# The chunk matrices of a DeltaNet layer as products of 64x64 tiles

## The chip, the cores and the metric
One Trainium2 chip, all 8 NeuronCores, each with its own 64 rows of the 512-row sequence. The metric is device microseconds of the slowest core. All arithmetic is fp32; where it says fp32r, an operand is split into a high and a low part by hand.

## The reference, cut to what matters
One encoder layer: an input projection feeds (A) a bidirectional gated DeltaNet of 8 heads with head size 128 and (B) windowed attention; then an output projection, a cross-attention into 256 memory tokens, a SwiGLU FFN and a final norm. The change is all in A. For every head, the sequence is cut into 8 chunks of C = 64 rows:

```python
g = cumsum(g.reshape(B, H, N, C), -1)
decay = exp(where(tril, g[..., :, None] - g[..., None, :], -inf))   # C x C for each chunk
m = where(tril_strict, einsum('bhncd,bhnsd->bhncs', k * beta, k) * decay, 0)
t_mat = triangular_solve(eye + m, eye)                              # (I + m)^-1, C x C
u = t_mat @ v_beta;  w = t_mat @ (k_beta * exp(g))
a_intra = einsum('bhncd,bhnsd->bhncs', q, k) * decay
# scan over the chunks: v_new = u - w S; o = q S + a v_new; S = S * gl + k^T v_new
```

All these matrices are 64 x 64, one for each chunk, and there is nothing between one chunk and the next but the state S.

## The kernel before, in words
Each core computes the keys and values of the whole sequence for all heads. It takes the eight chunks in pairs: chunk 2c sits on partitions 0 to 63, chunk 2c+1 on partitions 64 to 127. A chunk matrix is kept as one of two 64x64 blocks on the diagonal of a 128x128 tile, with zeros beside them, and four such tiles (TILES = 4) fill 512 columns: `A` (K K^T with decay and beta), `T` (the transposed inverse as it grows), `Yt`, `Z` (the inverse), `E` and `Es` (decays), `cg`. The masks in the constants (`C_INCL`, `C_AFTER`, `C_LEVEL`) have the same layout.

The loop `for i in range(H + 1)` runs over the heads and once more (i = 8) for the core's own chunk of all heads in the backward direction. Each engine walks the same list `events(i)` of 24 slots and picks what is its own, so the order on every engine is written out by hand. In an iteration are interleaved:
- the stages of head i: conv taps (`tap`, DVE, L991), `silu`, `decay` (PE L641 into bank 4, ACT exp L804, POOL L1145 and L1149), `sq`/`kn` (norms), `tr` (transposes of k and v L655 and L659, K K^T L660, DVE `A` L1004, POOL starts `Z` L1161 and L1162), `kq` L665, `tt` (transpose of `Z` on PE, L673, copied to `T` by ACT L848);
- five levels of the inverse: `y` (PE L681: four products A x T, then DVE `Yt` L1016 with a mask), and `xt` (PE L687: Z x Yt, which DVE subtracts from `T` at L1020; PE L688: Yt x Z, subtracted from `Z` at L1022). Each of the three is a call of `four`, that is four products of 128x128 by 128x128, and each writes one bank of PSUM (4, 5, 6);
- the scan of head i-1, one step in a slot: `r` (PE L692, DVE `zb` L1026), `u` (PE L700, Z by `zb`, ACT `nb` L852), `sn` (PE L706, DVE `St` L1038 to L1052), all in bank 7. `zb` has two buffers, of which one half of the partitions is written and the other is zero;
- the projection of head i+1 (`dn`, PE L552 to L579, by `FILL_SLOTS` two to a slot in slots 0 to 12 and one in each `y` slot after that). Its weights are split by ACT (L527) and DVE or POOL (L534). i = 7 has the projections z and q in their place (L544, L545), i = 8 has `q` and `skv` (L751 to L753).

PE takes its instructions in order. A `matmul` of fp32 operands is two pairs LDWEIGHTS and MATMUL in the trace, one of fp32r operands or a transpose is one pair. After the loop, `own_events` uses the last `Z` and `ATb` (`ub` L1296, `ob` L1308), and output projection, cross-attention and FFN follow.

Of the kernel before, what the change touches and what calls it, by code (L numbers as in the profile page):

```python
# [22 lines left out]
ALU = mybir.AluOpType  # L23
# [36 lines left out]
C_INCLF = C_INCL + 5 * P  # L60
C_AFTER = C_INCLF + P
C_LEVEL = C_AFTER + 5 * P
C_ID = C_LEVEL + LEVELS * P
# [77 lines left out]
def constants(core):  # L141
# [7 lines left out]
    cst = np.zeros((P, N_CST), np.float32)  # L149
    for t in range(TILES):  # L150
        for half in range(2):
            cols = slice(half * OWN, (half + 1) * OWN)
            at = lambda base: slice(base + t * P + half * OWN, base + t * P + (half + 1) * OWN)
            cst[:, at(C_INCL)] = incl[fwd[2 * t + half]][:, cols]
            cst[:, at(C_AFTER)] = after[fwd[2 * t + half]][:, cols]
            cst[half * OWN:(half + 1) * OWN, C_DF + t] = fwd[2 * t + half]
            cst[half * OWN:(half + 1) * OWN, C_NZT + t] = 2 * t + half != CORES - 1 - core or core == 0
    cst[:, C_INCL + 4 * P:C_INCL + 5 * P] = incl[False]
    cst[:, C_INCLF:C_INCLF + P] = incl[True]
    cst[:, C_AFTER + 4 * P:C_AFTER + 5 * P] = after[False]  # L160
    for lv in range(LEVELS):
        s = 1 << lv
        cst[:, C_LEVEL + lv * P:C_LEVEL + (lv + 1) * P] = (r // (2 * s) == c // (2 * s)) & (r // s != c // s)
# [199 lines left out]
def build(nc, a, out):  # L363
# [109 lines left out]
    over = lambda m, n=TILES: m.unsqueeze(1).to_broadcast([P, n, P])  # L473
    quad = lambda t: t.rearrange("p (c n) -> p c n", c=TILES)
# [6 lines left out]
    def incl_of(i):  # L481
        return cst[:, C_INCL:C_INCL + TILES * P].rearrange("p (c n) -> p c n", c=TILES) if i < H \
            else over(col(C_INCL + 4 * P))

    def after_of(i):
        return cst[:, C_AFTER:C_AFTER + TILES * P].rearrange("p (c n) -> p c n", c=TILES) if i < H \
            else over(col(C_AFTER + 4 * P))

# [70 lines left out]
    def tensor_dn(pe):  # L559
# [40 lines left out]
        for i in range(H + 1):  # L600
            par = i % 2
            kT = B["kT"][:, par, :] if i < H else B["kown"][:, :, :].rearrange("p h t -> p (h t)")
            Z = B["Z"][:, par]
# [6 lines left out]
            for kind, e in events(i):  # L610
# [10 lines left out]
                elif kind == "gsum":  # L621
                    pe.wait_ge(*once("g_done"))
                    c0 = GT * 32
                    for t in range(GT):
                        m = col(C_INCL + t * P) if t < OWN_F else col(C_INCLF)
                        pe.matmul(ps[6][:, c0 + t * H:c0 + (t + 1) * H], m, B["g"][:, t, :], start=True, stop=True)
                    c0 += GT * H
                    for t in range(TILES):
                        pe.matmul(ps[6][:, c0 + t * H:c0 + (t + 1) * H], col(C_AFTER + t * P), B["g"][:, t, :],
                                  start=True, stop=True)  # L630
# [5 lines left out]
                elif kind == "decay":  # L636
# [3 lines left out]
                    m = incl_of(i)  # L640
                    four(4, lambda o, c: pe.matmul(o, B["cg"][:, c, :], m[:, c, :], start=True, stop=True)).then_inc(S("decay"), 1)  # L641
# [8 lines left out]
                elif kind == "tr":  # L650
# [5 lines left out]
                    else:  # L656
# [3 lines left out]
                    four(6, lambda o, c: pe.matmul(o, kT[:, c * P:(c + 1) * P], kT[:, c * P:(c + 1) * P],  # L660
                                                   start=True, stop=True)).then_inc(S("kk"), 1)
                elif kind == "kq":
                    if i < H:
                        pe.wait_ge(S("kd"), i + 1)
                        pe.matmul(ps[4][:, 0:OWN], kT[:, T - P:T], B["qown"][:, i, :], start=True, stop=True).then_inc(S("kq"), 1)  # L665
                    else:
                        q = B["qown"][:, :, :].rearrange("p h t -> p (h t)")
                        four(4, lambda o, c: pe.matmul(o, kT[:, c * P:(c + 1) * P], q[:, c * P:(c + 1) * P],
                                                       start=True, stop=True)).then_inc(S("kq"), 1)
# [609 lines left out]
    def tensor_post(pe):  # L1279
        for kind, e in own_events():  # L1280
# [21 lines left out]
            elif kind == "ob":  # L1302
                pe.wait_ge(S("new8"), e + 1)
                pe.wait_ge(S("at"), H + 1)
                if e:
                    pe.wait_ge(S("osb"), e)
# [590 lines left out]
```

## Time and profile before
| | |
|---|---|
| median of 3 runs | 1218.02 us (1212.81 to 1219.33) |
| profiled execution | 1214.8 us, the span of its slowest core (0) is 1212.7 us |
| spans of the 8 cores in it | 1193.8 to 1212.7 us |
| PE busy, slowest core | 1038.3 us, 86% |
| DVE, ACT, POOL busy | 839.4, 636.2, 175.1 us |
| head loop, i = 0 to 8 | from about 93 to 620 us of the span |

Times are counted from the start of the span on core 0. "Granted clock" is the part of TensorE's full clock that it got. In a row of matmuls the time from start to start is what one costs; the duration of a record is longer, as matmuls overlap. A line such as `x8 ... 1.06` spans from the first start to the last end of eight.

### The profile page before, as it was taken

Reading aid. Unit: us, or ns where it says so; the run is one execution under the profiler, and the core shown is the slowest. Engines: PE = TensorE matmul, PEld = TensorE weight load, DVE = VectorE, ACT = ScalarE, POOL = GpSimd, SP = SyncE. Lnnn points to the kernel's source line nnn. Section 1 sums busy time; section 2 is a strip of 40 time slices with the busy share of each in tenths; the row PEclk is TensorE's granted clock in tenths of the full one; section 3 lists DMA queues with packets and bytes.
Section 4 is the critical chain, followed back from the end, with each engine's and each line's share of the span. In section 5 each row is a group of like instructions: output and inputs, shape, how many; then the busy total and the mean of one; then the engine's idle time right before and its main releaser. Section 6 shows DMA issues by size and latency. Waiting matters only on the chain.

```text
span 1212.7 us, 13929 instructions; the slowest of 8 cores (1193.8 to 1212.7 us)
## 1 busy us (share of the span) xinstructions
PE 1038.3 (86%) x5080; PEld 800.0 (66%) x5080; DVE 839.4 (69%) x1143; ACT 636.2 (52%) x899; POOL 175.1 (14%) x237
## 2 busy tenths in 40 slices
PE   4889898989898997787999887889888889888886
PEld 3678787878787876576987744546555546555463
DVE  6763747565665757687566587588888797777967
ACT  5532242333424142656144576587776677666766
POOL 5422222231313220302170000000000000000000
PEclk9767789999999999798999898798998898888988
DMA  9422021211112114777324599779999999999993
GB/s 274 134 66 65 26 66 53 66 53 52 54 52 79 45 52 130 236 216 216 115 88 148 153 334 308 265 245 331 338 335 330 335 329 333 334 336 337 326 333 113
DMA packets 66770, 233.46 MB, mean 193 GB/s; under 512 B 9296, under 2 KB 9552, under 8 KB 65360
## 3 DMA queue, kind: packets, MB, share of 16 engines
q1 hardware_dynamic: 66704, 232.59, 59.5%
q8 instruction: 40, 0.66, 0.2%
q14 instruction: 26, 0.21, 0.1%
HBM read 232.04 MB, written 0.52 MB: 192 GB/s over the span
## 4 chain that ended last, share of the span: by engine, by line
PE 45%; DVE 19%; ACT 13%; DMA 13%; issue 8%; SPq 1%; POOL 1%; ACTq 0%; DVEq 0%; POOLq 0%
DVE w_lo L534 8%; ACT w_hi L527 7%; PE ps L544 5%; PE ps L545 4%; DMA w_more<-w_g 4%; DMA w_raw<-w_g 4%; PE ps L552 4%; PE ps L553 3%; PE ps L555 3%; PE ps L687 3%; PE ps L1467 3%; PE ps L681 3%; PE ps L688 3%; DMA w_raw<-w_qm 2%; DMA w_raw<-w_dn 2%
## 5 line engine op out<-in xcount | busy, mean ns | idle before, releaser
L534 DVE TENSOR_TENSOR w_lo<-w_raw,w_hi 128x1024 fp32r<-128x1024 f32 (+1 forms) x242 | 286.1, 1196 | 126.5 <-ACT w_hi L527 124.8
L527 ACT ACTIVATE w_hi<-w_raw 128x1024 fp32r<-128x1024 f32 (+1 forms) x256 | 254.9, 1002 | 117.9 <-PE ps L579 47.9
L534 DVE TENSOR_TENSOR w_lo<-w_more,w_hi 128x1024 fp32r<-128x1024 f32 x176 | 210.3, 1223 | 25.8 <-ACT w_hi L527 24.3
L527 ACT ACTIVATE w_hi<-w_more 128x1024 fp32r<-128x1024 f32 x176 | 184.9, 1058 | 44.8 <-PE ps L545 27.8
L544 PE MATMUL ps<-w_hi,np 128*128 128x512 f32 x368 | 173.1, 471 | 25.9 <-DVE w_lo L534 22.7
L545 PE MATMUL ps<-w_lo,np 128*128 128x512 f32 x368 | 154.8, 421 | 0.0
L552 PE MATMUL ps<-xhl,w_hi 128*128 128x512 f32 x256 | 122.9, 480 | 25.8 <-DVE w_lo L534 21.8
L544 PEld LDWEIGHTS ps<-w_hi,np 128*128 128x128 f32 x368 | 76.3, 207 | 96.6 <-DVE w_lo L534 71.9
L553 PE MATMUL ps<-xhl,w_hi 128*128 128x512 f32 x256 | 107.7, 421 | 0.0
L555 PE MATMUL ps<-xhl,w_lo 128*128 128x512 f32 x256 | 107.6, 420 | 0.0
L544 PE MATMUL ps<-w_hi,hp 128*128 128x512 f32 x176 | 79.5, 452 | 6.0 <-DVE w_lo L534 4.5
L545 PEld LDWEIGHTS ps<-w_lo,np 128*128 128x128 f32 x368 | 76.2, 207 | 11.8 <-issue 0.5
L852 ACT ACTIVATE nb<-ps,beta 128x128 f32<-128x128 f32 x56 | 20.3, 362 | 109.8 <-PE ps L700 109.3
L552 PEld LDWEIGHTS ps<-xhl,w_hi 128*128 128x128 f32 x256 | 53.6, 209 | 33.1 <-issue 23.4
L545 PE MATMUL ps<-w_lo,hp 128*128 128x512 f32 x176 | 70.4, 400 | 0.0
L544 PEld LDWEIGHTS ps<-w_hi,hp 128*128 128x128 f32 x176 | 33.7, 191 | 44.3 <-DVE w_lo L534 35.1
L555 PEld LDWEIGHTS ps<-xhl,w_lo 128*128 128x128 f32 x256 | 53.0, 207 | 12.1
L553 PEld LDWEIGHTS ps<-xhl,w_hi 128*128 128x128 f32 x256 | 53.7, 210 | 4.5
L700 PE MATMUL ps<-zb,Z 128*128 128x128 f32 x128 | 29.5, 314 | 29.3 <-DVE zb L1026 18.9
L688 PE MATMUL ps<-Z,Yt 128*128 128x128 f32 x360 | 49.7, 283 | 0.1
L681 PE MATMUL ps<-T,A 128*128 128x128 f32 x360 | 49.5, 283 | 0.1
L688 PEld LDWEIGHTS ps<-Z,Yt 128*128 128x128 f32 x360 | 45.0, 197 | 1.2 <-DVE Yt L1016 0.3
(343 smaller groups left out, 1905.8 us busy)
## 6 DMA issues: line engine op xcount, KB each, us to landing
w_more<-w_g SPq DMA_DIRECT2D x54, 512.0 KB, 15.9
w_more<-w_down SPq DMA_DIRECT2D x52, 512.0 KB, 14.3
w_raw<-w_dn SPq DMA_DIRECT2D x64, 384.0 KB, 3.1
w_more<-w_up SPq DMA_DIRECT2D x46, 512.0 KB, 18.1
w_raw<-w_up SPq DMA_DIRECT2D x42, 512.0 KB, 17.9
w_raw<-w_down SPq DMA_DIRECT2D x36, 512.0 KB, 14.8
w_raw<-w_g SPq DMA_DIRECT2D x34, 512.0 KB, 15.7
w_raw<-w_z SPq DMA_DIRECT2D x16, 512.0 KB, 5.5
```

The costliest lines, as they stand in the source:

```text
L527: act.activation(w_hi[:, n % R_W, 0:wide(n)], raw_tile(n), ACT.Copy).then_inc(S("hi_done"), 1)
L534: engine.tensor_tensor(w_lo[:, n % R_W, 0:wide(n)], raw_tile(n), w_hi[:, n % R_W, 0:wide(n)].bitcast(F32), ALU.subtract).then_inc(lo_done( ...
L544: pe.matmul(ps[bank][:, :], x_own, parts[0][:, c0:c0 + 512], start=start, stop=False)
L545: return pe.matmul(ps[bank][:, :], x_own, parts[1][:, c0:c0 + 512], start=False, stop=stop)
L552: pe.matmul(o, wh, h_, start=start and clears, stop=False, skip_group_check=skip)
L553: pe.matmul(o, wh, l_, start=False, stop=False, skip_group_check=skip)
L555: ins = pe.matmul(o, wl, h_, start=False, stop=stop, skip_group_check=skip)
L681: four(4, lambda o, c: pe.matmul(o, B["A"][:, c, :], B["T"][:, c, :], start=True, stop=True)).then_inc(S("y"), 1)
L687: four(5, lambda o, c: pe.matmul(o, Z[:, c, :], B["Yt"][:, c, :], start=True, stop=True)).then_inc(S("t"), 1)
L688: four(6, lambda o, c: pe.matmul(o, B["Yt"][:, c, :], Z[:, c, :], start=True, stop=True)).then_inc(S("x"), 1)
L700: pe.matmul(ps[7][:, P:2 * P], B["Z"][:, hp, e // 2, :], B["zb"][:, e % 2, :], start=True, stop=True)\
L1467: ins = pe.matmul(ps[7][:, (4 * i + c) * OWN:(4 * i + c + 1) * OWN], src[:, c * P:(c + 1) * P], ii, start=True, stop=True)
```

## The change
A chunk matrix is kept as 64 columns, the even chunk's on partitions 0 to 63 and the odd one's on 64 to 127, so that four pairs fill 256 columns and there are no zero blocks. Every product of such matrices is two: rows 0 to 63 of both operands into partitions 0 to 63 of PSUM, and rows 64 to 127 into 64 to 127 (64 rows and 64 columns of the array each). `four` of 128x128 becomes `eight` of 64x64. K K^T has 128 rows and 64 columns in each of its eight. The transpose of `Z` becomes a product with the identity. `u` multiplies the one half that counts. Elementwise work on DVE, ACT and POOL is on 256 columns, and the constants have 1,088 columns less.

```diff
+    half_rows = [slice(k * OWN, (k + 1) * OWN) for k in range(2)]
+    def blocks_of(t):
+        return t.rearrange("p c n -> p (c n)")[:, 0:TILES * OWN].rearrange("p (c n) -> p c n", c=TILES)
+    A, Tm, Yt, E, Es, cg = (blocks_of(B[name][:, :, :]) for name in ("A", "T", "Yt", "E", "Es", "cg"))
+            def eight(bank, f):
+                for c in range(TILES):
+                    for half, rows in enumerate(half_rows):
+                        ins = f(ps[bank][rows, c * OWN:(c + 1) * OWN], c, half, rows)
+                return ins
+            def products(bank, left, right):
+                return eight(bank, lambda o, c, half, rows: pe.matmul(o, left[rows, c, :], right[rows, c, :], start=True, stop=True))
...
-                    four(4, lambda o, c: pe.matmul(o, B["cg"][:, c, :], m[:, c, :], start=True, stop=True)).then_inc(S("decay"), 1)
+                    products(4, cg, incl_of(i)).then_inc(S("decay"), 1)
...
-                    four(6, lambda o, c: pe.matmul(o, kT[:, c * P:(c + 1) * P], kT[:, c * P:(c + 1) * P],
-                                                   start=True, stop=True)).then_inc(S("kk"), 1)
+                    chunk = lambda c, half: slice((2 * c + half) * OWN, (2 * c + half + 1) * OWN)
+                    eight(6, lambda o, c, half, rows: pe.matmul(o, kT[:, chunk(c, half)], kT[:, chunk(c, half)],
+                                                                start=True, stop=True)).then_inc(S("kk"), 1)
...
-                    four(5, lambda o, c: pe.transpose(o, Z[:, c, :], ident)).then_inc(S("tt"), 1)
+                    products(5, Z, over(ii)).then_inc(S("tt"), 1)
...
-                    four(4, lambda o, c: pe.matmul(o, B["A"][:, c, :], B["T"][:, c, :], start=True, stop=True)).then_inc(S("y"), 1)
+                    products(4, A, Tm).then_inc(S("y"), 1)
...
-                        four(5, lambda o, c: pe.matmul(o, Z[:, c, :], B["Yt"][:, c, :], start=True, stop=True)).then_inc(S("t"), 1)
-                    four(6, lambda o, c: pe.matmul(o, B["Yt"][:, c, :], Z[:, c, :], start=True, stop=True)).then_inc(S("x"), 1)
+                        products(5, Z, Yt).then_inc(S("t"), 1)
+                    products(6, Yt, Z).then_inc(S("x"), 1)
...
-                    pe.matmul(ps[7][:, P:2 * P], B["Z"][:, hp, e // 2, :], B["zb"][:, e % 2, :], start=True, stop=True)\
+                    rows = half_rows[e % 2]
+                    pe.matmul(ps[7][rows, P:2 * P], Z_of(hp)[rows, e // 2, :], B["zb"][rows, e % 2, :], start=True, stop=True)\
...
-                    dve.tensor_tensor(B["Yt"][:, :, :], quad(ps[4][:, :]), over(col(C_LEVEL + e * P)), ALU.mult).then_inc(S("yev"), 1)
+                    dve.tensor_tensor(Yt, quad(ps[4]), over(col(C_LEVEL + e * OWN, OWN)), ALU.mult).then_inc(S("yev"), 1)
...
+        after(pool_own, pool, pool.memset(B["newf"][0:OWN, :, :], 0.0))
```

In the same way: the ten small products of `gsum` (L626, L629) become twenty of 64 rows; `kq` writes only partitions 64 to 127; `ub` and `ob` have two products with 64 rows for one each; ACT L852 and DVE L1010 work on 64 partitions; the zeros that POOL wrote into `zb` at the start go into `nb`, and half of `newf` is zeroed once, after the first `halos`.

## Rows read from the trace of the kernel before
**Rows 1.** The page: busy time of the engines; PE's busy tenths and clock in slices.
```profile
PE 1038.3 (86%) x5080; PEld 800.0 (66%) x5080; DVE 839.4 (69%) x1143; ACT 636.2 (52%) x899; POOL 175.1 (14%) x237
...
PEclk9767789999999999798999898798998898888988
```
**Rows 2.** Windows, one for each head: length, busy time (instructions), clock, DMA share, GB/s.
```profile
core 0: us, PE busy (x) PEld busy (x) DVE busy (x) ACT busy (x) POOL busy (x), PEclk, DMA share, GB/s
...
214.20:269.30 55.10, 49.67 (x320) 43.38 (x319) 34.02 (x66) 19.67 (x37) 13.46 (x22) 1.00 0.19 58
269.30:324.40 55.10, 51.04 (x319) 44.54 (x318) 33.96 (x66) 19.63 (x37) 13.48 (x22) 0.97 0.19 58
324.40:379.50 55.10, 49.69 (x319) 43.36 (x318) 33.99 (x66) 19.65 (x37) 13.46 (x22) 1.00 0.19 58
```
**Rows 3.** Chain that ended last, 324.4 to 379.5: start, length, what.
```profile
341.04 0.89 PE ps L681 x8
...
343.07 0.89 PE ps L687 x8
343.97 0.89 PE ps L688 x8
...
353.60 0.35 DVE St L1040
...
354.53 0.61 DVE Yt L1016
...
366.62 1.75 DVE qown L991
```
**Rows 4.** Groups by line in 324.4 to 379.5: busy, mean ns | idle before.
```profile
L681 PE MATMUL ps<-T,A 128*128 128x128 f32 x40 | 5.4, 278 | 0.0
L688 PE MATMUL ps<-Z,Yt 128*128 128x128 f32 x40 | 5.4, 278 | 0.0
...
L687 PE MATMUL ps<-Yt,Z 128*128 128x128 f32 x32 | 4.4, 282 | 0.1
...
L700 PE MATMUL ps<-zb,Z 128*128 128x128 f32 x16 | 3.5, 303 | 3.0 <-DVE zb L1026 2.6 <-DVE zb L1031 0.4
L1016 DVE TENSOR_TENSOR Yt<-ps,cst 128x512 f32<-128x512 f32 x5 | 3.4, 688 | 0.9 <-PE ps L681 0.9
```
**Rows 5.** Timeline of PE near 391.5: start, length, instruction.
```profile
391.66 0.33 PE L665 MATMUL ps<-qown,kT 128*128 128x64 f32 x2
391.80 0.48 PE L552 MATMUL ps<-xhl,w_hi 128*128 128x512 f32 x1
```
**Rows 6.** Timeline and one line's view (ns min/median/max): loads with 64 rows.
```profile
730.90 0.32 PEld L1211 LDWEIGHTS ps<-cst,h 64*128 64x128 f32 x4 [0.76 <-DVE h L1258]
...
L1211 PEld LDWEIGHTS ps<-cst,h x32: 134/138/140, 730.9 to 796.3; 64*128 64x128 f32 x32
```
**Rows 7.** Timeline: products of 128 rows, then of 64, then of 128.
```profile
673.67 0.58 PE L1376 MATMUL ps<-vs,pT 128*128 128x128 f32 x2
...
673.88 0.18 PEld L1376 LDWEIGHTS ps<-vs,pT 64*128 64x128 f32 x1
...
673.99 0.18 PEld L1376 LDWEIGHTS ps<-vs,pT 64*128 64x128 f32 x1
...
674.09 0.27 PE L1376 MATMUL ps<-vs,pT 64*128 64x128 f32 x1
674.29 0.14 PEld L1365 LDWEIGHTS ps<-cst,p 128*128 128x128 f32 x1
```
**Rows 8.** Timeline of weight loads near 24.4: 128, 64, 32 and 128 columns.
```profile
24.24 0.19 PEld L579 LDWEIGHTS ps<-xq,w_lo 128*128 128x128 f32 x1
24.35 0.14 PEld L596 LDWEIGHTS ps<-xhl,wghl 128*64 128x64 f32 x1
24.41 0.11 PEld L597 LDWEIGHTS ps<-xhl,wghl 128*32 128x32 f32 x1
```
**Rows 9.** Groups by line, whole span: elementwise work of 256 and 512 columns.
```profile
L1711 DVE TENSOR_TENSOR hid<-gT,ps 128x256 f32<-128x256 f32 x11 | 4.6, 422 | 42.2 <-ACT gT L1592 42.2
...
L1161 POOL TENSOR_TENSOR Z<-A,cst 128x512 f32<-128x512 f32 x9 | 12.4, 1375 | 28.8 <-DVE A L1004 28.8
```
**Rows 10.** DMA issues: KB each, us to landing.
```profile
cst<-cst SPq DMA_DIRECT2D x1, 1559.5 KB, 22.5
```
**Rows 11.** Windows, two stretches of different clock in the head loop (columns as rows 2).
```profile
186.00:314.90 128.90, 115.28 (x741) 100.49 (x741) 82.00 (x156) 43.63 (x81) 33.34 (x59) 1.00 0.18 55
314.90:318.30 3.40, 3.40 (x11) 2.83 (x10) 3.27 (x9) 0.85 (x1) 0.00 (x0) 0.50 0.13 44
```

More of the change, by code:

```diff
@@ L59 @@
 C_INCL = 0
[L60 to L63, printed above, removed]
+C_INCLF = C_INCL + 5 * OWN
+C_AFTER = C_INCLF + OWN
+C_LEVEL = C_AFTER + 5 * OWN
+C_ID = C_LEVEL + LEVELS * OWN
 C_ONE = C_ID + P
@@ L664, in tensor_dn @@
                         pe.wait_ge(S("kd"), i + 1)
-                        pe.matmul(ps[4][:, 0:OWN], kT[:, T - P:T], B["qown"][:, i, :], start=True, stop=True).then_inc(S("kq"), 1)
-                    else:
-                        q = B["qown"][:, :, :].rearrange("p h t -> p (h t)")
-                        four(4, lambda o, c: pe.matmul(o, kT[:, c * P:(c + 1) * P], q[:, c * P:(c + 1) * P],
-                                                       start=True, stop=True)).then_inc(S("kq"), 1)
+                        pe.matmul(ps[4][OWN:P, 0:OWN], kT[:, T - OWN:T], B["qown"][:, i, :], start=True, stop=True)\
+                            .then_inc(S("kq"), 1)
+                    else:
+                        eight(4, lambda o, c, half, rows: pe.matmul(o, kT[:, chunk(c, half)], B["qown"][:, 2 * c + half, :],
+                                                                    start=True, stop=True)).then_inc(S("kq"), 1)
                 elif kind == "tt":
@@ L847, in scalar_dn @@
                     act.wait_ge(S("y"), 5 * i)
[L848 removed]
+                    act.activation(Tm, quad(ps[5]), ACT.Copy).then_inc(S("t0"), 1)
                 elif kind == "u":
                     act.wait_ge(S("u"), 8 * h + e + 1)
[L851 to L852 removed]
+                    rows = half_rows[e % 2]
+                    dst = B["nb"][rows, e % 2, :] if e < 7 else B["newf"][rows, h, :]
+                    act.activation(dst, ps[7][rows, P:2 * P], ACT.Copy, scale=B["beta"][rows, e // 2, h:h + 1]).then_inc(S("new"), 1)
                 elif kind == "xs":
@@ L1189, in build @@
     msq, macc = B["A"], B["T"]
-    half_rows = [slice(k * OWN, (k + 1) * OWN) for k in range(2)]
     quarter = lambda b: slice(b * 512, (b + 1) * 512)
@@ L1295, in tensor_post @@
                     pe.wait_ge(S("new8"), e)
-                pe.matmul(ps[6][:, e * DH:(e + 1) * DH], B["Z"][:, H % 2, e, :], z8[:, e, :], start=True, stop=True)\
-                    .then_inc(S("ub"), 1)
+                for rows in half_rows:
+                    ins = pe.matmul(ps[6][rows, e * DH:(e + 1) * DH], Z_of(H % 2)[rows, e, :], z8[rows, e, :], start=True, stop=True)
+                ins.then_inc(S("ub"), 1)
             elif kind == "qs":
@@ L1306, in tensor_post @@
                     pe.wait_ge(S("osb"), e)
+                for k, rows in enumerate(half_rows):
+                    o = ps[7][rows, e * DH:(e + 1) * DH]
+                    pe.matmul(o, ATb[rows, e, :], new8[rows, e, :], start=True, stop=False, skip_group_check=True)
                 o = ps[7][:, e * DH:(e + 1) * DH]
-                pe.matmul(o, B["ATb"][:, e, :], new8[:, e, :], start=True, stop=False, skip_group_check=True)
                 for k in range(2):
```

78 lines of the change are left out of this document (38 added, 40 removed).

## The prediction
> **What bounds the kernel now.** I read the page first. PE is busy for 86% of the span, and the clock row shows that it mostly had nine tenths or more of its full clock [rows 1]. Then one window for each head: the middle heads take 55.1 us each, alike to the last digit, with PE busy for some 50 us and DVE for 34 [rows 2] and a DMA share of 0.19. So in the head loop, where all of the change is, the order on PE is what counts, not the transfer of weights.
>
> Then the chain of waits of one head. It has three parts. From 333 to 359 us it lies on PE nearly without a break: groups of eight records (four fp32 products) at 0.89 us, one behind the other [rows 3]. Once in that part it leaves PE for about 2.1 us, through evictions and the scan's state update, `St` at 353.60 and `Yt` at 354.53. From 360 to 378 it lies on DVE's conv taps (a `qown` tap of 1.75 us is the longest piece) and on ACT, and from 327 to 333 on the norms. In the last two parts PE has a little room. In the first it has none: L681, L687 and L688 sat idle for 0.0, 0.1 and 0.0 us [rows 4].
>
> **The products.** In a head of 55.1 us L681, L687 and L688 have 40 + 32 + 40 = 112 records, that is 14 groups of four products, and 5.4 + 4.4 + 5.4 = 15.2 us busy with overlaps counted in [rows 4]; start to start a group is 0.89 us (from 343.07 to 343.97) [rows 3], 0.111 us a record. `decay` and K K^T are two more groups of that size. After the change a group has 16 records of 64 columns with 64-column weights. What such a record costs alone: at L665, with 64 moving columns, two records span 0.33 us [rows 5] and one lasts about 0.275 (the mean of an fp32 record is 0.278 [rows 4]), so the second starts 0.055 after the first; the weight load of 64 columns keeps the next load waiting 0.06 us, from 24.35 to 24.41 [rows 8]; four loads with 64 rows at L1211 start 0.06 apart, (0.32 - 0.138) / 3 [rows 6]. So if the two diagonal places take turns, a group costs 16 x 0.055 to 0.06 = 0.88 to 0.96 us, nothing less than now. If the product at partitions 0 to 63 and that at 64 to 127 run beside each other, it is half, 0.44 to 0.48. No row of this trace has two products in different rows of the array close together. The bounds are 0.44 and 0.96; I take 0.47, since the two share neither rows nor columns nor partitions of PSUM, and keep both ends. Then 16 groups save 16 x (0.89 - 0.47) = 6.7 us a head on PE, of which some 15 groups are on the chain: 6.3 us. `tt` was four transposes in 0.44 us (four records); it becomes 16 records, 0.47 or 0.9: 0 to +0.5.
>
> **The switches.** The change also puts products of 64 rows between products of 128 rows, and the trace shows what that costs. At L1376 the last 128-row record starts at 673.67; the first load with 64 rows only at 673.88, and the load after it at 673.99 [rows 7]. Undisturbed, loads and products follow at 0.11. So the first 64-row product streams at about 673.98, 0.31 after its predecessor instead of 0.11: 0.20 lost. Back again it is the same: 674.09 to a load at 674.29, 0.20 before even the load can start. In the new kernel a 64-column load costs 0.05 less than 0.11 on the way in, and a 64-column record is shorter to wait for on the way out, so I take 0.17 + 0.17 = 0.35 us for a round trip; bounds 0.1 and 0.45. Weight loads of other widths show no such hole (0.11 and 0.06 apart [rows 8]), so K K^T and `kq`, with all 128 rows, are priced without one, bound +0.4 us a head.
>
> How many round trips: from the order of the events, a middle head has 14 runs of 64-row work on PE: `u` alone four times, `decay`, `u` + `tt`, `y1`, `xt1` + `u` + `y2`, `xt2`, `y3`, `u` + `xt3`, `y4`, `xt4` + `u` + `y5`, `xt5`. Head 0 has 9 with `gsum`, i = 7 and 8 have 16 each: 125 in all, some 44 us of PE if nothing hides them. In a middle head 8 lie in the part that PE bounds, and `decay` ends the chain: 9 x 0.35 = +3.2 us. The `u` runs in slots 0 to 9 lie beside the DVE taps and cost little: +0.2.
>
> The Trainium skill says the same of switches: in "TensorEngine Tiling (Array Packing)", section "Key Properties", changing the tiling mode drains TensorE, while tiles of one mode work in parallel. By the first half alone the head would be dearer by the sum above; by both it is the forecast. The drain agrees with rows 7; that tiles run in parallel is shown by no row here.
>
> **Evictions.** `Yt`, `T`, `Z` and `A` on DVE are 15 operations a head at 688 ns [rows 4]; one of 128x256 with an operand in PSUM takes 422 [rows 9]: 0.27 us less each, 4 us a head of DVE, most of it beside PE. On the chain are two or three: -0.6 us. DVE's weight split and the scan's `zb` come a little earlier, and PE waited 3.0 us a head at L700 [rows 4]; I count -0.2. With the shorter products the levels come closer to the limit of their own chain (product, `Yt`, product, `T`, next product): 2 x (0.47 + 0.2 to the end of the last record) + 2 x 0.45 = 2.2 us, against a level of about 4.1 now and 3.3 after (4.1 - 3 x 0.42 + about 1.4 runs x 0.35); so PE stays the later one, but with `St` or a weight split between them on DVE some levels will wait. I give back +0.6 us a head for it. POOL's two operations on `Z`, 1.38 us each [rows 9], become some 0.7 each; in i = 7 they are on the chain, about -2 us once, elsewhere fills hide them. ACT's exp and copy are behind fills as well.
>
> **Small edits.** `gsum`: twice the records with half the load width, 0. Constants: 1,088 columns x 128 x 4 bytes = 544 KB less of 1559.5 KB [rows 10]; the weights queue behind it on SP while the start waits for transfers: 0 to -3 us, I take -1. Zeroing half of `newf`: about 1 us of POOL, while it waits for `g_done` anyway; if not hidden, +1 once. `ub` and `ob`: 8 round trips after the loop, but two or four on a chain of ACT and DVE: +1.
>
> **The sum.** Head: -6.3 (products) + 3.2 and 0.2 (switches) - 0.6 and -0.2 (evictions) + 0.6 (levels) = -3.1 us. Seven middle heads -22; head 0 and i = 8 have the same 16 groups, head 0 with fewer runs and at a lower clock, i = 8 with 16 runs: -4 and -3; POOL in i = 7 -2, constants -1, tail +1. Together -31 us against 1214.8: 1184. The median of the runs shown is 1218.0, 3 above the profiled execution, so as a median 1187. What comes after the loop has the same work and moves forward as a whole.
>
> **Rivals.** *The two places take turns* (slower). If PE takes the two diagonal places one after the other, a group stays at 0.88 to 0.96 us: the -6.3 becomes +0.3, `tt` adds 0.5, and the drains stay: 0.3 + 0.5 + 3.2 + 0.2 - 0.6 - 0.2 = +3.4 us a head, some +24 to +30 over nine iterations: 1243. It decides from a group cost of about 0.68 us (where 15 groups save just what 9 drains cost). For it: no row shows concurrency, both places write one bank of PSUM, each fp32 product is two records in a row on one place, and PE starts matmuls in order. Against it: their rows, columns and partitions are disjoint. The Trainium skill has a rule for it: "TensorEngine Tiling (Array Packing)", "Gotcha 1: PSUM Pressure", has different row tiles unable to use one PSUM bank at the same time. No row here bears on it; if it holds for disjoint partitions too, this rival is the outcome.
>
> *The gain is eaten* (about the same). Products run together but the level chain, DVE's taps and the scan take over: -3.1 turns into about 0, or the drain is 0.45. In the part with the taps nothing can be won. Also a less busy PE may be granted half clock more often: the loop had 3.4 us at 0.50 (1.2 GHz), behind 129 us at 1.00 (2.4 GHz) [rows 11], and each such stretch costs about 1.7 us; three more in the heads cost 5. Time 1210 to 1218.
>
> *More than forecast.* A round trip at 0.15 instead of 0.35 and 0.44 a group give -5 us a head: 1170.
>
> **How the numbers follow.** Forecast with the upside 0.56 (own range 1170 to 1203), turns 0.30 (1225 to 1252), eaten 0.14. What a measurement can tell from no change is about 0.5%, 6 us: 1212 to 1224 is "same". From the first, nearly all is faster; from the third, half is; from turns, a tenth is same. Faster 0.58, same 0.13, slower 0.29. Leaving out the far half of the slow rival and the far end of the upside, the range is 1170 to 1240.
>
> **What would show it.** Right: the four L681 products as 16 records within about 0.65 us from first start to last end (1.06 now); loads at 64 rows 0.15 to 0.2 us behind the last 128-row record; middle heads of about 52 us; DVE `Yt` at 420 ns. Wrong: 16 records in 0.9 us or more, records alternating at 0.055, heads above 57 us. If the drains are not to be seen, the heads fall to 49. A clock row with more slices at 7 or lower in the loop would speak for the eaten gain.

## The result, and the profile after
The changed kernel takes 1178.62 us (median of 4 runs, 1173.52 to 1219.86) against 1216.65 for the kernel before (4 runs, 1212.81 to 1219.33): ratio 0.9676, 95% interval 0.9611 to 0.974. Its profiled execution took 1173.52 us, with a span of 1171.7 us on core 4. The forecast was 1187 in a range of 1170 to 1240. Its longest run, 1219.86 us, is in a slower state, in which the cores of one die show a granted clock of 0.78 to 0.79 instead of 0.94; the ratios in this document leave such runs out, the medians of microseconds do not. On a second chip, where all the experiments ran, the ratio is 0.9759 (0.9742 to 0.9776): 1178.57 against 1206.99. The kernel before is 10 us faster there; "Before again" below is about that.

The page, the lines that answer to [rows 1]:

```profile
PE 994.7 (85%) x6384; PEld 726.8 (62%) x6384; DVE 804.2 (69%) x1143; ACT 636.2 (54%) x899; POOL 150.4 (13%) x238
...
PEclk9979899999999997989999997889998989888989
```

PE has 1,304 more records and 44 us less busy time; DVE has 35 us less. At the start the clock digits are 9979 where they were 9767.

Windows of the middle heads on core 4 (columns as in [rows 2]):

```profile
144.00:195.90 51.90, 46.58 (x459) 37.63 (x459) 30.05 (x66) 19.63 (x36) 10.83 (x22) 1.00 0.20 62
195.90:247.90 52.00, 46.67 (x459) 37.75 (x460) 30.15 (x66) 19.68 (x37) 10.82 (x22) 1.00 0.20 62
247.90:300.30 52.40, 48.26 (x459) 38.97 (x459) 30.12 (x66) 19.61 (x36) 10.72 (x22) 0.97 0.20 61
```

A head takes 52.0 us instead of 55.1, with 3 us less of PE and 4 us less of DVE in it.

The timeline of PE around one `y` group, first the products, then the weight loads (start, length, engine, line):

```profile
264.81 0.38 PE L729 MATMUL ps<-nb,kd 128*128 128x128 f32 x2
265.12 0.68 PE L623 MATMUL ps<-T,A 64*64 64x64 f32 x16
265.73 0.50 PE L561 MATMUL ps<-xhl,w_hi 128*128 128x512 f32 x1
...
264.81 0.19 PEld L729 LDWEIGHTS ps<-nb,kd 128*128 128x128 f32 x1
265.12 0.54 PEld L623 LDWEIGHTS ps<-T,A 64*64 64x64 f32 x16
265.73 0.19 PEld L561 LDWEIGHTS ps<-xhl,w_hi 128*128 128x128 f32 x1
```

Sixteen records fit in 0.68 us; eight took 1.06. Record by record, the trace has these starts of MATMULs at L623, one for each diagonal place:

```
265.119 265.126 | 265.226 265.233 | 265.284 265.291 | ... | 265.576 265.583
```

The two places start 7 ns apart, pair by pair. The first two pairs are 0.10 us apart, the others 0.058. That is 0.46 us from the first start to the last. The last record of L729 (128 rows) started at 264.92, so the first load with 64 rows is 0.20 behind it. The load of L561 at 265.73 is 0.15 behind the last record with 64 rows. Both holes have the size of those in [rows 7], where the array changes between 128 and 64 rows; such a hole is called a drain here.

The chain that ended last, 195.9 to 247.9 (start, length, what):

```profile
205.69 0.62 PE ps L682 x16
...
213.26 0.61 PE ps L623 x16
...
215.21 1.08 PE ps L623 x32
...
216.93 0.85 ACT w_hi L536
...
217.81 0.40 DVE w_lo L543
...
218.68 0.35 DVE St L1064
...
219.41 0.34 DVE T L1044
...
219.79 0.68 PE ps L623 x16
...
235.26 1.75 DVE qown L1015
```

It has the same parts as in [rows 3]. In the part of the levels it lies on PE and leaves it once, from 216.52 to 219.79: through a weight split on ACT and DVE, the scan's `St` and the eviction of `T`. That is 3.3 us, where the kernel before left PE for 2.2 (352.98 to 355.19). From K K^T to the DVE work behind the last `y` the chain took 25.3 us before (333.96 to 359.23) and takes 22.1 now (205.69 to 227.83), so this part holds all of the 3.1 us. Two groups one behind the other (x32) take 1.08 us, so the second adds some 0.46 to the 0.61 or 0.62 of the first. The 1.75 us tap on DVE has not changed.

Groups by line in the same head (busy, mean ns | idle before), which answer to [rows 4]:

```profile
L623 PE MATMUL ps<-T,A 64*64 64x64 f32 x80 | 3.4, 224 | 0.2 <-DVE T L1044 0.2
...
L1040 DVE TENSOR_TENSOR Yt<-ps,cst 128x256 f32<-128x256 f32 x5 | 2.1, 420 | 0.5 <-PE ps L623 0.5
...
L1185 POOL TENSOR_TENSOR Z<-A,cst 128x256 f32<-128x256 f32 x1 | 0.7, 729 | 1.5 <-DVE A L1028 1.5
```

The 40 records of L681, 5.4 us busy, are now 80 in 3.4 us, and PE sat idle for 0.2 us before them where it had been 0.0. `Yt` takes 420 ns instead of 688. POOL's operation on `Z` takes 0.73 us instead of 1.38.

### The profile page after: what moved, and what is told of

It is laid out like the page before. It is cut to its first block, busy times and chain, and to the rows that moved or that the text cites. A ratio compares the mean times of both kernels' runs of the same rounds, so it can differ in the third digit from the quotient of the medians.

```text
span 1171.7 us, 16539 instructions; the slowest of 8 cores (1156.7 to 1171.7 us)
## 1 busy us (share of the span) xinstructions
PE 994.7 (85%) x6384; PEld 726.8 (62%) x6384; DVE 804.2 (69%) x1143; ACT 636.2 (54%) x899; POOL 150.4 (13%) x238
## 4 chain that ended last, share of the span: by engine, by line
PE 42%; DVE 21%; ACT 14%; DMA 14%; issue 8%; SPq 1%; POOL 0%; ACTq 0%; DVEq 0%; POOLq 0%
DVE w_lo L543 9%; ACT w_hi L536 7%; PE ps L553 6%; PE ps L623 6%; PE ps L554 5%; PE ps L561 5%; DMA w_raw<-w_g 4%; DMA w_more<-w_g 4%; PE ps L562 3%; PE ps L564 3%; PE ps L1492 3%; DMA w_raw<-w_dn 2%; DMA w_more<-w_qm 2%; DVE kT L1015 2%; DMA w_more<-w_out 2%
## 5 line engine op out<-in xcount | busy, mean ns | idle before, releaser
L561 PE MATMUL ps<-xhl,w_hi 128*128 128x512 f32 x256 | 121.5, 475 | 28.2 <-DVE w_lo L543 23.5
L562 PE MATMUL ps<-xhl,w_hi 128*128 128x512 f32 x256 | 105.1, 410 | 0.0
L564 PE MATMUL ps<-xhl,w_lo 128*128 128x512 f32 x256 | 104.4, 408 | 0.0
L561 PEld LDWEIGHTS ps<-xhl,w_hi 128*128 128x128 f32 x256 | 50.8, 198 | 44.9 <-issue 30.3
L876 ACT ACTIVATE nb<-ps,beta 64x128 f32<-64x128 f32 x56 | 20.3, 362 | 97.3 <-PE ps L723 96.8
L562 PEld LDWEIGHTS ps<-xhl,w_hi 128*128 128x128 f32 x256 | 51.1, 200 | 4.4
L723 PE MATMUL ps<-zb,Z 64*64 64x128 f32 x128 | 27.4, 295 | 27.0 <-DVE zb L1050 16.0
L1492 PE MATMUL ps<-cst,gsb 128*128 128x64 f32 x88 | 16.3, 347 | 27.5 <-DVE usb L1731 27.5
L1050 DVE SCALAR_TENSOR_TENSOR zb<-ps,neg,vt 64x128 f32<-64x128 f32 x56 | 19.6, 349 | 28.4 <-PE ps L714 28.0
L553 PE MATMUL ps<-w_hi,yp 128*128 128x512 f32 x64 | 29.2, 456 | 9.8 <-DVE w_lo L543 6.6
```

The costliest lines, as they stand in the source:

```text
L553: pe.matmul(ps[bank][:, :], x_own, parts[0][:, c0:c0 + 512], start=start, stop=False)
L561: pe.matmul(o, wh, h_, start=start and clears, stop=False, skip_group_check=skip)
L562: pe.matmul(o, wh, l_, start=False, stop=False, skip_group_check=skip)
L564: ins = pe.matmul(o, wl, h_, start=False, stop=stop, skip_group_check=skip)
L723: pe.matmul(ps[7][rows, P:2 * P], Z_of(hp)[rows, e // 2, :], B["zb"][rows, e % 2, :], start=True, stop=True)\
L876: act.activation(dst, ps[7][rows, P:2 * P], ACT.Copy, scale=B["beta"][rows, e // 2, h:h + 1]).then_inc(S("new"), 1)
```

## Where the time went, segment by segment
A head is measured here as the time from the start of its `exp` of the decays (ACT L804, L827 after) to that of the next head, in the profiled execution, as the median over the eight cores. "Start" is what precedes the first of these; i = 8 ends at the first weight load of the products behind the loop (L1290, L1312 after).

| kernel | ratio to before (95%) | start | head 0 | i = 2 | i = 3 | i = 6 | i = 7 | i = 8 |
|---|---|---|---|---|---|---|---|---|
| before, first chip | | 93.4 | 62.2 | 55.1 | 55.1 | 59.4 | 62.4 | 58.9 |
| after, first chip | 0.9676 (0.9611-0.974) | 88.1 | 54.8 | 51.9 | 52.4 | 56.3 | 59.2 | 54.3 |
| before, second chip | (1 run) | 91.9 | 59.4 | 55.1 | 55.1 | 59.4 | 62.3 | 58.2 |
| after, second chip | 0.9759 (0.9742-0.9776) | 88.5 | 54.4 | 51.9 | 52.2 | 56.3 | 59.2 | 54.3 |
| halves apart | 1.0026 (1.0009-1.0043) | 89.4 | 57.7 | 55.3 | 55.5 | 59.5 | 60.3 | 59.1 |
| more switches | 0.9871 (0.9842-0.9899) | 88.9 | 57.2 | 54.4 | 54.0 | 58.1 | 57.8 | 55.9 |
| wide evictions | 0.9843 (0.9822-0.9864) | 86.6 | 56.8 | 53.1 | 52.9 | 57.1 | 60.8 | 55.0 |
| constants padded | 0.9758 (0.9735-0.9781) | 89.9 | 54.7 | 52.0 | 52.4 | 56.3 | 59.2 | 54.8 |
| u of 128 rows | 0.9832 (0.9789-0.9876) | 87.1 | 54.4 | 53.4 | 52.6 | 57.0 | 58.3 | 55.3 |
| y before scan | 0.9868 (0.985-0.9886) | 88.8 | 54.8 | 54.1 | 53.7 | 58.0 | 60.1 | 55.1 |
| both | 0.9894 (0.9878-0.991) | 86.4 | 54.4 | 54.3 | 54.2 | 58.6 | 59.1 | 55.6 |
| narrow evictions, on before | 0.9959 (0.9942-0.9977) | 91.8 | 58.1 | 54.7 | 54.8 | 58.5 | 61.4 | 57.7 |
| kq whole | 0.9725 (0.9707-0.9744) | 86.8 | 54.3 | 51.7 | 51.7 | 56.0 | 57.2 | 54.7 |
| kq whole, decay by u | 0.9707 (0.9686-0.9727) | 86.2 | 56.4 | 51.3 | 51.3 | 54.9 | 56.9 | 56.4 |

(In the last row the `exp` itself moved, so its head 0 and i = 8 are cut at another place.) From the end of i = 8 to the end of the span, before and after take 594.7 and 594.0 us on the second chip. The whole spans there differ by 32 us in the median of the cores (1200.5 and 1168.4), but by 28 in the slowest core, which the metric goes by (1206.0 and 1177.8). The start varies by up to 2 us between kernels that do the same there, so the heads carry the readings. A difference of heads below is the mean over i = 1 to 6 on the second chip.

## Experiments

**The changed kernel again, beside the others.**


> The changed kernel once more, unedited, on the same chip as the next three, to have their difference to it. On the chip of the first experiments the kernel before took 1206, not 1217 us. Theory A (the change is worth what it saves a head, some 3.1 us in each of nine iterations and 2 us at the start, whatever the clock does): ratio 0.974 to 0.978. Theory B (a tenth of the full clock more in the first 180 us is part of the change, through PE's lower load): ratio 0.965 to 0.97 again.


It took 1178.57 us against 1206.99, with a middle head of 52 us. The change is worth 28 us here, 2.4% (theory A).

**Halves apart.** All four products of the even chunks, then all four of the odd ones.
```diff
-                for c in range(TILES):
-                    for half, rows in enumerate(half_rows):
+                for half, rows in enumerate(half_rows):
+                    for c in range(TILES):
```


> The changed kernel, but each group of eight products has its four of partitions 0 to 63 first and its four of partitions 64 to 127 behind them. Theory A (the gain is that two neighbouring products, one at either diagonal place, run beside each other; only neighbours can, since PE starts products in order): a group of 16 records goes from 0.46 back to some 0.9 us, 15 groups a head lose 0.44 each, a middle head goes from 52.0 to about 58.5 us, and the time from 1178.6 to about 1235, slower than the kernel before. Theory B (PE takes whatever place is free from its queue, or a record of 64 columns is simply cheaper than it seemed): groups stay within 0.1 us of 0.46, heads at 52 us, time within 0.5% of 1178.6.


1209.26 us against 1206.21: the whole gain is gone, from the order of the same products alone. (`eight` also makes K K^T, whose order changes with the rest.) PE on core 0 (timeline):

```profile
277.50 0.38 PE L729 MATMUL ps<-nb,kd 128*128 128x128 f32 x2
277.81 0.96 PE L623 MATMUL ps<-T,A 64*64 64x64 f32 x16
278.71 0.50 PE L561 MATMUL ps<-xhl,w_hi 128*128 128x512 f32 x1
```

0.96 us from first start to last end instead of 0.68, and 0.74 from start to start. The single records tell why; which place one belongs to is read here from the order and the even spacing. Place 1's eight start from 277.813 to 278.270. Place 2's first starts at 278.101, while three of place 1's eight are still to come, and its last at 278.557. So neither theory had it whole: PE does start a product of the other place ahead of earlier instructions, but in this order only for the last three of eight records. The changed kernel shows such overtaking by line: a `u` of one place has records at 221.442 and 221.602 (L723), and the group behind it in the program starts at 221.455 and 221.562 (L623), ahead of the second. Of the two orders that were run, only the alternating one has the two places side by side all through a group; how far apart two products may stand was not tried.

The run also checks the point at which the slow rival decides. At 0.74 us a group the forecast's sum gives 15 x (0.74 - 0.89) + 3.2 + 0.2 - 0.6 - 0.2 + 0.6 = +0.9 us a head; measured is +0.2 (55.3 against 55.1) in most heads and +0.4 in the mean of six. A second group behind a first costs less than 0.74: in the chain of core 6 such a pair (x32) takes 1.47 us and one alone 0.89, so the second adds 0.58. Alternation is worth 3.3 us a head. 15 groups at 0.28 would be 4.2; between the first `y` and the DVE work behind the last one this chain never leaves PE, where that of the changed kernel leaves it for 3.3 us, so a part of what PE gains turns into waiting.

**More switches.** In i = 0 to 6, five weight passes of the fill are split by one lone product of 64x64.
```diff
+        if between:
+            between()
...
+        def lone():
+            pe.matmul(ps[3][0:OWN, 0:OWN], cst[0:OWN, C_ID:C_ID + OWN], cst[0:OWN, C_ID:C_ID + OWN], start=True, stop=True)
...
-            ins = pass_all(pe, parts, (1 + j) * DH, [(ps[j][:, :], xh[:, k, :], xl[:, k, :], True)], st, sp_)
+            ins = pass_all(pe, parts, (1 + j) * DH, [(ps[j][:, :], xh[:, k, :], xl[:, k, :], True)], st, sp_,
+                           between=lone if h > 0 and e % (2 * KD) >= 2 * KD - 5 else None)
```


> The changed kernel with one extra product of 64 rows, 64 columns and 64 moving columns (cst by cst, into a bank that nobody reads) between the second and third product of each projection event in the last five slots that have one, for heads 1 to 7: five more round trips between 128 and 64 rows an iteration, 35 in all, four of the five in the part that PE bounds. Theory A (each way costs about 0.17 to 0.2 us at which PE does nothing): 0.11 us for two records and 0.35 for the round trip, 4 x 0.46 = +1.8 us for each of the first seven iterations, +13 us. Theory B (the drain shows in the records only, and costs nothing): 4 x 0.11 = 0.4 us an iteration, +3 us.


1191.8 us. Against the changed kernel's ratio that is 0.0112 x 1207 = 13.5 us for 35 round trips, 0.39 us each; heads are 1.9 us longer, 0.39 for each of the five. The trace has what it costs on PE: from the record of L562 ahead of the lone product to that of L593 behind the pass it is 0.92 us, against 0.47 in the changed kernel (L562 to L587, the same instructions). Of these 0.45 us the lone product's two records are about 0.11. That leaves 0.34 for the round trip, so the forecast's 0.35 stands, and of the 0.45 some 0.39 shows in the time.

**Wide evictions.** `Yt`, `T` and `Z` on DVE work on 512 columns again (the 256 real ones twice), the products stay.
```diff
-                    dve.tensor_tensor(Yt, quad(ps[4]), over(col(C_LEVEL + e * OWN, OWN)), ALU.mult).then_inc(S("yev"), 1)
+                    dve.tensor_tensor(whole(B["Yt"][:, :, :]), twice(quad(ps[4])), mask, ALU.mult).then_inc(S("yev"), 1)
```


> The changed kernel, but DVE writes and reads 512 columns again for Yt, T and Z in the five levels (the second 256 columns are a repetition or constants that nobody reads); products, layout and everything else as changed. Theory A (the gain is PE's, evictions lie beside it): DVE has 14 x 0.27 = 3.8 us more a head, of which 0.8 to 1.5 shows, since the levels are now shorter than they were: heads at 53 to 53.5 us, time +8 to +14 over 1178.6. Theory B (the narrower evictions are what made heads shorter, as each level is a chain of product, eviction, product, eviction): 3 us a head, heads back at 55, +27 us.


1186.98 us, 10 us more by the ratios, and heads +0.8. In its profile four cores ran at a granted clock of 0.81 for some 140 us behind the loop, so the heads, which end before that stretch, are the better reading. The mirror image, on the kernel before:

**Narrow evictions.**
```diff
-                    dve.tensor_tensor(B["Yt"][:, :, :], quad(ps[4][:, :]), over(col(C_LEVEL + e * P)), ALU.mult)
+                    dve.tensor_tensor(B["Yt"][:, 0:2, :], quad(ps[4][:, :])[:, 0:2, :], over(col(C_LEVEL + e * P), 2), ALU.mult)
```


> The kernel before with its products of 128x128 untouched, but DVE evicts Yt, T and Z only for the first 256 of 512 columns (tiles 2 and 3 of the chunk matrices stay unfinished, so half of the chunks' inverses are left out). Theory A (most of the gain is on PE, and the evictions lie beside it): a middle head goes from 55.1 to between 54.1 and 54.9 us, the whole by -4 to -10 us. Theory B (DVE's 4 us less a head are the gain): heads of about 52 us, the whole by -25 or more.


1202.37 us, heads -0.5; this kernel leaves half of the chunks' inverses unfinished. In both, the evictions are the smaller part: 0.5 us a head beside the long products, 0.8 beside the short ones, out of 3.1. A step's price depends on what stands beside it: where PE needs 0.89 us a group, DVE's 0.69 is hidden; where PE needs 0.46, more of it shows.

**Constants padded.** The 1,088 columns come back as zeros.
```diff
-N_CST = C_R_OWN + CORES
+N_CST = C_R_OWN + CORES + 17 * OWN
```


> The changed kernel with 1,088 columns of zeros behind its constants, so that their transfer has the size that it had before (544 KB more). The stretch up to the first exp of the decays became 5.3 us shorter (median of cores, 93.4 to 88.1). Theory A (half of that or more is the smaller transfer, with weights queued behind it): the stretch is 2 to 5 us longer again, and so is the time. Theory B (it is the clock: in the profile of the kernel before, most cores had 0.81 of the clock for 130 to 175 us of the start, and none in the profile of the changed one): stretch and time stay within 1 us, where the clock is the same.


0.9758 against 0.9759: no difference. The start is 1.4 us longer (89.9 against 88.5), about the size of its variation.

**u of 128 rows.** `u` multiplies all 128 rows by the full `zb` again, into the same 64 partitions.
```diff
-                    pe.matmul(ps[7][rows, P:2 * P], Z_of(hp)[rows, e // 2, :], B["zb"][rows, e % 2, :], start=True, stop=True)\
+                    pe.matmul(ps[7][rows, P:2 * P], Z_of(hp)[:, e // 2, :], B["zb"][:, e % 2, :], start=True, stop=True)\
```


> The changed kernel with u as a product of all 128 rows by 64 columns, the other half of zb being zero as in the kernel before (zeroed once, by POOL). A product of 128 rows and 64 columns needs no drain. So the four round trips for u alone go away, but u no longer joins xt to y twice: 12 runs of 64 rows an iteration for 14, and in the part that PE bounds 10 for 8. Theory A (only switches on the part that PE bounds cost time): +0.5 us a head, +4 us. Theory B (each switch costs, the scan's own chain through u included, as it is paced by r, u and sn with a drain in each u): 2 x 0.35 = -0.7 us a head, -6 us.


1192.1 us (7 runs, 1180.12 to 1225.52), with 1181.49 in the profiled one. The runs scatter too much to say by how much it is slower; but its interval lies above the changed kernel's, and its heads are 0.7 us longer. The holes did not go, they became more, so the expectation's premise, that a product of 128 rows by 64 columns needs no drain, is refuted. On core 1 the last record of a `u` starts at 159.00 and the 64-row load of `tt`, with which it had been one run, at 159.20. Another `u`'s last record starts at 186.83 and L561's load with 128 rows at 187.03. Of the core's 64 `u` products 61 have 0.20 us there, for even chunks (partitions 0 to 63) and odd ones alike. So for the drain a product of 128 rows by 64 columns seems to be as different from one of 128 by 128 as a product of 64 rows is. The changed kernel's timeline bears it out, at `kq` L687:

```profile
207.96 0.38 PE L714 MATMUL ps<-St,kT 128*128 128x128 f32 x2
208.27 0.19 PEld L687 LDWEIGHTS ps<-qown,kT 128*64 128x64 f32 x2
208.27 0.33 PE L687 MATMUL ps<-qown,kT 128*64 128x64 f32 x2
...
208.53 0.19 PEld L561 LDWEIGHTS ps<-xhl,w_hi 128*128 128x128 f32 x1
```

L714's last record starts at 208.07, the load at 208.27; L687's last at 208.38, the next load at 208.53. K K^T at L682, also 128 rows by 64 columns, has the same holes of 0.20 and 0.15 (205.42 to 205.62, and 206.09 to 206.24). Its 16 records start in pairs too, 6 to 7 ns apart, and take 0.46 us from 205.623 to 206.086, although both of a pair use all 128 rows: here only columns and partitions are disjoint.

**kq whole.** `kq` has 128 columns again; DVE reads the upper half as in the changed kernel.
```diff
-                        pe.matmul(ps[4][OWN:P, 0:OWN], kT[:, T - OWN:T], B["qown"][:, i, :], start=True, stop=True)
+                        pe.matmul(ps[4][:, 0:OWN], kT[:, T - P:T], B["qown"][:, i, :], start=True, stop=True)
```


> The changed kernel, with the kq product writing all 128 partitions again (128 columns of weights, as before), of which DVE still reads only the upper half. Theory A (a product of 128 rows into partitions 64 to 127 also drains PE, 0.20 us in and 0.15 out, as the changed kernel's trace shows at L687): PE regains 0.2 to 0.3 us in each head; as kq stands on the path only in part, heads shorten by 0.1 to 0.3 us and the ratio to before is 0.973 to 0.976, against 0.976 for the changed kernel. Theory B (only a change of rows drains): the holes stay, 0.976 or a little more because the load is longer.


1175.05 us against 1207.84, and the holes are gone (core 1, products, then loads):

```profile
208.42 0.38 PE L714 MATMUL ps<-St,kT 128*128 128x128 f32 x2
208.64 0.33 PE L687 MATMUL ps<-qown,kT 128*128 128x64 f32 x2
208.78 0.48 PE L561 MATMUL ps<-xhl,w_hi 128*128 128x512 f32 x1
...
208.53 0.30 PEld L687 LDWEIGHTS ps<-qown,kT 128*128 128x128 f32 x2
208.76 0.19 PEld L561 LDWEIGHTS ps<-xhl,w_hi 128*128 128x128 f32 x1
```

From the last start of L714 to the end of L561's record it is 0.96 us with the drains (208.07 to 209.03) and 0.73 without (208.53 to 209.26). Heads are 0.2 us shorter, as many as PE has gained there. The drain is shown; what it is worth in the whole is less sure, since the interval still touches the changed kernel's.

**kq whole, decay by u.** Beside that, the decays move one slot up, directly behind `u`.
```diff
-HEAD_STAGES = {1: [("tap", 1)], 2: [("tap", 2)], 3: [("tap", 3)], 4: [("tap", 4)], 5: [("silu", 0)], 7: [("decay", 0)],
+HEAD_STAGES = {1: [("tap", 1)], 2: [("tap", 2)], 3: [("tap", 3)], 4: [("tap", 4)], 5: [("silu", 0)], 6: [("decay", 0)],
```


> As the run before it, and the decays of a head are moved from slot 7 to slot 6, directly behind a u product, so that u and the decays are one run of 64-row products instead of two: one round trip less in a head. Theory A (each round trip costs 0.35 to 0.4 us on PE wherever PE bounds): another 0.1 to 0.4 us a head, ratio 0.970 to 0.975. Theory B (in these slots the conv taps on DVE bound, so a drain there costs nothing): heads as in the run before within 0.1 us. If waiting for POOL's cg holds up PE in the new place, heads grow by up to 1 us.


1172.97 us. Heads are 0.6 us shorter than in kq whole (51.3 against 51.7 in i = 2 and 3, more in those after them), more than the 0.34 of one round trip. The edit does a second thing: in the changed kernel the chain ran through the whole `decay` group (195.27, 0.61 us), and in this one it passes `decay` by, through ACT's `nb` and `exp`. So the 0.6 us are not the price of a switch alone, and the run does not tell the two apart. It is the fastest of all: its interval lies wholly below the changed kernel's. From kq whole its interval does not part, and its profile takes 2.8 us more than kq whole's behind the loop, in the median.

**y before scan, and both.** In slots 15, 17, 19 and 21 the `y` group goes ahead of the scan step, so that it joins the 64-row run; "both" adds `u` of 128 rows.
```diff
+        late = s in (15, 17, 19, 21)
-        if i >= 1 and s < len(SCAN):
+        if i >= 1 and s < len(SCAN) and not late:
...
+        if i >= 1 and late:
+            out.append(SCAN[s])
```


> The changed kernel, but in slots 15, 17, 19 and 21 the step of the scan stands behind y, not ahead of it, so that y follows xt directly: in the part that PE bounds 6 runs of 64 rows for 8, 12 for 14 in all. Theory A (the drains are what is left to win there): -0.7 us a head, -6 us. Theory B (y then waits for the eviction of T, about 0.2 us more than the product of Z covers, and the scan comes later): 0 to +1 us a head, 0 to +8 us.

> The edits of the two kernels before this one together: u with 128 rows, and the scan's step behind y in slots 15 to 21. Eight runs of 64 rows an iteration for 14: decay, tt, y1, xt1+y2, xt2+y3, xt3+y4, xt4+y5, xt5. Theory A (drains cost 0.35 us a round trip where PE bounds, and half of that elsewhere): 2 x 0.35 there, 4 x 0.17 elsewhere, -1.4 us a head, -12 us against the changed kernel. Theory B (evictions and the scan take over): within 3 us of it.


1191.18 and 1194.56 us: slower than the changed kernel by 13 and 16 us, heads by 1.8 and 2.4. The chain of y before scan shows what took the place of the drain (start, length, what):

```profile
218.72 0.64 PE ps L626 x16
219.35 0.02 issue
219.38 0.43 DVE T L1047
219.81 0.04 issue
219.85 0.68 PE ps L626 x16
...
226.86 0.43 DVE T L1047
...
230.61 0.43 DVE T L1047
```

`y` needs `T`, and DVE's eviction of `T` starts only when the 16 records before it are done. With the scan's product and a fill between them PE had work meanwhile; with `y` in front it stands still. The chain enters `T` four times in 217 to 235 (9.1% of it); in the changed kernel it does so once in the head. In this kernel, then, a run was not worth merging where the later product waited for an eviction of the earlier one.

**Before again.**


> The kernel before once more, without an edit, for its clock row. In the first profile of before, six of the eight cores ran for some 130 to 175 us near the start at a granted clock of 0.81, and the changed kernel never did. Theory A: that stretch is not a property of the kernel; it comes in some executions of either. Then here the stretch up to the first decays and heads 0 and 1, which were 93.4, 62.2 and 58.5 us, are near 89, 59.5 and 55.5 us if no such stretch appears, and the profiled execution is near 1207. Theory B: the kernel before, with its products of 128x128 alone, draws this clock regularly: 93, 62 and 58 us again with 0.81 on most cores.


1207.81 us. The first 155.6 us in windows, of before on the first chip, core 0 and then core 5 (columns as in [rows 2]):

```profile
0.00:93.40 93.40, 67.63 (x278) 54.83 (x279) 59.89 (x79) 41.39 (x71) 39.19 (x39) 0.80 0.51 158
93.40:155.60 62.20, 54.65 (x291) 47.80 (x290) 33.37 (x66) 18.13 (x32) 13.75 (x22) 0.78 0.14 45
...
93.40:155.60 62.20, 52.42 (x310) 44.36 (x308) 34.54 (x69) 21.33 (x37) 14.28 (x24) 0.95 0.18 51
```

and of the same kernel on the second chip, core 7:

```profile
93.40:155.60 62.20, 52.37 (x302) 44.22 (x301) 34.42 (x68) 19.35 (x34) 15.55 (x25) 0.95 0.17 51
```

In the first profile core 0 has a granted clock of 0.78 in head 0, core 5 has 0.95. The second chip's core 7 has 0.95 too, and no core of it has a stretch at 0.81 at all. The segments differ by 1.5 us in the start, 2.8 in head 0 and, with 58.5 against 55.1, 3.4 in i = 1: 7.7 us, of the 9 to 10 by which the medians differ. The first profile says the same within itself: its cores 4 and 5, which had no such stretch there, took 60.0 and 59.1 us for head 0 and 55.5 and 55.1 for i = 1. The changed kernel's first profile has no stretch at 0.81, but "wide evictions" has one on four cores and "y before scan" on two, of some 140 us each, from 592 and 603 us on, behind the loop. That is what theory A says: it comes in some executions of either layout, if not at the same place. Only the start, 91.9 us, is longer than A had it. Why all of the first chip's executions of before were long and those of after were not is not settled.

## Why the forecast was right, and where it was not
**The products.** Confirmed: 0.46 us a group against 0.47 forecast. Both diagonal places work side by side in one bank of PSUM, and "halves apart" shows that the gain hangs on it. The slow rival, "the two places take turns", does not hold as written. Its reason "PE starts matmuls in order" is wrong as it stands (L623 ahead of L723 above), but there is something in it: in the order of "halves apart" five of the eight records of each place run alone, and the head is back at 55.3. The forecast had not asked for the order of the products; that the kernel alternates is what made it come true.

In the Trainium skill, "TensorEngine Tiling (Array Packing)", section "Key Properties", tiles of one mode work in parallel; the starts 7 ns apart agree. The Trainium skill, "TensorEngine Tiling (Array Packing)", "Gotcha 1: PSUM Pressure", would have had the two row tiles unable to share a bank; here they write one bank with starts 7 ns apart, on partitions 0 to 63 and 64 to 127, and the measurement decides.

**The switches.** The price was right (0.34 us on PE and 0.39 in the time, lone product included, in "more switches"). Two steps about them missed. K K^T and `kq` were priced without a drain, from [rows 8], where loads of 64 and 32 columns follow at once; products of 128 rows into half of the columns do drain in the changed kernel, which is two more round trips a head: "kq whole" took one of them away for 0.2 us a head, so the two together are about at the bound of +0.4 if K K^T's costs as much. And the four round trips of `u` alone, among the taps, were priced at 0.05 each; whether that holds no run shows, as moving the decays took away one of them and the `decay` group from the chain at once. What the nearest row shows holds for its own shape and place only.

**The evictions.** Forecast -0.6 and -0.2 us a head. Measured 0.8 when they are undone in the changed kernel and 0.5 when made alone in the one before, so the size was right. The give-back on the levels was too small: the chain leaves PE for 3.3 us in a head and had left it for 2.2, which is +1.1 where +0.6 was forecast, and by the way that was forecast, a weight split and `St` ahead of an eviction.

**The head.** Forecast 52.0; measured 51.9 to 52.9 in i = 1 to 5, on either chip, and 52.0 in the median. That it meets the forecast to the tenth is in part luck. The count of 15 groups on the chain was too high: between K K^T and the last `y` the chain passes through 13 groups before and 11 after, as some lie beside the one excursion from PE. This and the terms below and above that came out dearer (two more drains, a larger give-back) were made up for by others, such as round trips that also lie beside the excursion; the experiments do not size each of them.

**The small terms.** i = 8: -3 forecast, -3.9 measured on the second chip. Head 0: -4 and -5.0. POOL in i = 7: -2 more than the others was forecast and nothing came; i = 7 shortens by 3.1 us as its neighbours do. The chain of the kernel before did run through POOL's two operations there, for 2.15 and 2.14 us (506.32 and 508.54), and after the change it does not touch them (0.73 us each). But in their place it goes through the splits of z's weights on ACT and DVE and the scan's `zb` (from 472.71 to 475.55), so the step that failed is the one that took a shorter wait for a shorter path. Start: -1 forecast, -3.4 measured, of which the padded constants gave back 1.4; the rest is not traced to an edit. Tail: +1 forecast, -0.8 measured in the median.

**The total.** The forecast was -31 us against its own execution, a ratio of 0.9745. The change alone, with before undisturbed, is 0.9759, -28 us, and -32 in the median core. That the first comparison says -38 comes for some 8 us from the kernel before, six of whose cores had 0.81 of the clock for most of the time from 26 to 186 us in that profile. The clock digits 9767 at the left of [rows 1] showed it. The forecast took the executions shown as the base, and had no term for what a higher clock in that stretch gives back. With the 7.7 us taken off, it would have been 1179.

**The gain is eaten**, the third rival, did not come, but both of its mechanisms did in small: the longer excursion of the chain, and the clock. In the changed kernel's i = 4 the five cores with a granted clock of 0.97 took 52.8 or 52.9 us and the three with 1.00 took 51.9 or 52.0; in the kernel before, core 0 took 55.1 at 0.97 as at 1.00 [rows 2].

**More than forecast**, the rival at 1170, gave -5 us a head. Its 0.15 a round trip is refuted, and the heads did not shorten by 5. The result is as close to its 1170 as to 1187, for the reason just given and not for its own.

## What to carry to other kernels
Small block-diagonal fp32 products are worth splitting onto both diagonal places of TensorE, but with the places alternating in the program, and with 64-row work gathered into as few runs as its waits allow; count 0.35 us for every switch there and back on PE's path. Merging two runs cost more than the switch where the second had to wait for an eviction of the first. Look at the clock row of the kernel before, stretch by stretch, before taking its time as the base.

## What the hardware showed that was not expected
- Products of the two places start 7 ns apart with 0.058 us from pair to pair, and a record of one place can start ahead of earlier ones of the other (L623 ahead of L723; three of eight in "halves apart"); with eight in a row on one place, a group is 0.74 us instead of 0.46.
- A product of 128 rows by 64 columns between products of 128 by 128 had holes of 0.20 and 0.15 us (L687 and L682; `u` of 128 rows had the 0.20 as well), while the loads in [rows 8], also of 64 and 32 columns, had none. The partitions of the output are not the reason, as even and odd chunks had the same hole. That the operands in [rows 8] are fp32r is one difference left; it was not tried.
- Six of eight cores ran at a granted clock of 0.81 for 132 to 176 us, all of it between 22 and 219 us, in one profiled execution, and none did in another one of the same kernel.
